# One stage for gates and output projection with resident weights, and expert token lists from one-hot products

## The diff under test

Gate and out become one stage, tail. All 8 blocks of gate and branch weights are loaded into buffers of their own (wg, wbr, wbm). The units of the token quarters 0 and 1 come first, block by block; then those of quarters 2 and 3, and between them three output tiles for every four units, until 12 are done; the last four follow. MT has three buffers of 512 tokens. The branch results are loaded by quarters, the router product is made tile by tile into a bank of its own, and the other banks form one ring of seven.

The scatter of token numbers, its table and its constant are gone. In experts every assignment's list and place in it are computed on VectorE. Place becomes a one-hot row of 128 (64 operations on GpSimd), and list becomes two scaled one-hot rows of 96 (128 operations on VectorE); 64 matmuls add their products up to the token numbers. The first four expert weight gathers are issued before the GpSimd operations.

```diff
-        self.tokd = nc.dram_tensor("tokd", [32 * CAP, 1], I32, kind="Internal").ap()
...
+        m = Mem(nc, "g", mix0, hi)
+        self.MT = [m.new(f"MT{i}", 4096, BF16) for i in range(3)]
+        self.yrw = [m.new(f"yrw{i}", 2048, BF16) for i in range(2)]
+        self.yml = [m.new(f"yml{i}", 2048, BF16) for i in range(2)]
+        self.wg = [[m.new(f"wg{k}_{j}", 1024, BF16) for j in range(8)] for k in range(2)]
+        self.wbr = [m.new(f"wbr{j}", 512, BF16) for j in range(8)]
+        self.wbm = [m.new(f"wbm{j}", 512, BF16) for j in range(8)]
...
+        self.g_xT = [m.new(f"xT{i}", 1024, F32) for i in range(2)]
...
+        self.R_t = Ring("t", B[0:7])
+        self.R_l = Ring("l", B[7:8])
...
-    STAGES = [(b, s) for b in range(NB) for s in ("norm", "lat", "mix", "gate", "out")] + [(0, "experts"), (0, "final")]
+    STAGES = [(b, s) for b in range(NB) for s in ("norm", "lat", "mix", "tail")] + [(0, "experts"), (0, "final")]
...
+    def tail_order(self):
+
+        for j in range(8):
+            for tt in range(2):
+                yield "gate", 2 * j + tt, j, tt
+        done = 0
+        for u in range(16):
+            yield "gate", 16 + u, u % 8, 2 + u // 8
+            while done < (u + 1) * 3 // 4:
+                yield "out", done, 0, 0
+                done += 1
+        for i in range(done, 22):
+            yield "out", i, 0, 0
+
+    def sp_tail(self, e, b):
+        dma, at = self.T.dma, self.T.at
+
+        def branches(tt):
             sl = slice(tt * 512, (tt + 1) * 512)
-            e.now.dma_start(out=self.yrw[:].rearrange("p (c t) -> p c t", c=4)[:, :, sl], in_=self.yrd.rearrange("(c p) t -> p c t", p=128)[:, :, sl]).then_inc(*self.T.dma(f"y_in{tt}"))
-            e.now.dma_start(out=self.yml[:].rearrange("p (c t) -> p c t", c=4)[:, :, sl], in_=self.ymd.rearrange("(c p) t -> p c t", p=128)[:, :, sl]).then_inc(*self.T.dma(f"y_in{tt}", ("yin", b, tt)))
-
-    def pool_gate(self, e, b):
+            e.now.dma_start(out=self.yrw[tt % 2][:].rearrange("p (c t) -> p c t", c=4), in_=self.yrd.rearrange("(c p) t -> p c t", p=128)[:, :, sl]).then_inc(*dma(f"y_in{tt}"))
+            e.now.dma_start(out=self.yml[tt % 2][:].rearrange("p (c t) -> p c t", c=4), in_=self.ymd.rearrange("(c p) t -> p c t", p=128)[:, :, sl]).then_inc(*dma(f"y_in{tt}", ("yin", b, tt)))
+
+        branches(0)
+        branches(1)
...
+    def pool_tail(self, e, b):
         dma, at = self.T.dma, self.T.at
         for j in range(8):
...
+            e.now.dma_start(out=self.wg[0][j][:].rearrange("p (c n) -> p c n", c=8), in_=self.win[:, :, GRW0 + j * 128:GRW0 + (j + 1) * 128]).then_inc(*dma(f"w_gate{j}"))
...
+    def pe_tail(self, e, b):
+        inc, at, R = self.T.inc, self.T.at, self.R_t
+        hTv = self.hT[:].rearrange("p (q c t) -> p q c t", q=4, c=8)
+        for kind, n, j, tt in self.tail_order():
+            if kind == "out":
+                self.pe_out(e, b, n)
+                continue
+            yrv = self.yrw[tt % 2][:].rearrange("p (c t) -> p c t", c=4)
+            ymv = self.yml[tt % 2][:].rearrange("p (c t) -> p c t", c=4)
             e.wait_ge(*at("w_gate", b, j))
-            for tt in range(4):
-                sl = slice(tt * 512, (tt + 1) * 512)
-                for k in range(2):
-                    w = self.wg[k][p][:].rearrange("p (c n) -> p c n", c=8)
-                    pt = self.take(e, R, ("g", k, b, j, tt))
-                    for c in range(8):
-                        ins = e.on(e.eng.matmul(out=pt[:, :], lhsT=w[:, c, :], rhs=hTv[:, c, sl], start=c == 0, stop=c == 7))
-                    ins.then_inc(*inc("gate_pe", ("g", k, b, j, tt)))
-                w = self.wbr[p][:].rearrange("p (c n) -> p c n", c=4)
-                if j == 0:
-                    e.wait_ge(*at("yin", b, tt))
-                pt = self.take(e, R, ("b1", b, j, tt))
-                for c in range(4):
-                    ins = e.on(e.eng.matmul(out=pt[:, :], lhsT=w[:, c, :], rhs=yrv[:, c, sl], start=c == 0, stop=c == 3))
-                ins.then_inc(*inc("gate_pe", ("b1", b, j, tt)))
-                w = self.wbm[p][:].rearrange("p (c n) -> p c n", c=4)
-                pt = self.take(e, R, ("b2", b, j, tt))
-                for c in range(4):
-                    ins = e.on(e.eng.matmul(out=pt[:, :], lhsT=w[:, c, :], rhs=ymv[:, c, sl], start=c == 0, stop=c == 3))
-                ins.then_inc(*inc("gate_pe", ("b2", b, j, tt)))
-
-    def act_gate(self, e, b):
-        inc, at, R = self.T.inc, self.T.at, self.R_all
-        MTv = self.MT[:].rearrange("p (c t) -> p c t", c=8)
-
-        def half(n):
-            j, tt = n // 4, n % 4
+            for k in range(2):
+                w = self.wg[k][j][:].rearrange("p (c n) -> p c n", c=8)
+                pt = self.take(e, R, ("g", k, b, j, tt))
+                for c in range(8):
+                    ins = e.on(e.eng.matmul(out=pt[:, :], lhsT=w[:, c, :], rhs=hTv[:, tt, c, :], start=c == 0, stop=c == 7))
+                ins.then_inc(*inc("gate_pe", ("g", k, b, j, tt)))
...
+    def act_tail(self, e, b):
+        inc, at, R = self.T.inc, self.T.at, self.R_t
+        last = None
+
+        def half(n, j, tt):
+            if tt == 3 and j == 0:
+                e.wait_ge(*at("wo", b * 16 + 3, 1))
             e.wait_ge(*at("gs", b, n))
-            e.on(e.eng.activation(out=MTv[:, j, tt * 512:(tt + 1) * 512], in_=self.g_t[0][n % 2][:], func=AF.Copy, scale=0.5)).then_inc(*inc("gate_act", ("MT", b, n)))
-
-        for n in range(32):
-            j, tt = n // 4, n % 4
+            e.on(e.eng.activation(out=self.MT[tt % 3][:, j * 512:(j + 1) * 512], in_=self.g_t[0][n % 2][:], func=AF.Copy, scale=0.5)).then_inc(*inc("gate_act", ("MT", b, n)))
+
+        for kind, n, j, tt in self.tail_order():
+            if kind == "out":
+                if n == 12:
+                    half(*last)
+                self.act_out(e, b, n)
+                continue
             for k in range(2):
                 e.wait_ge(*at("g", k, b, j, tt))
                 if k == 0 and n >= 2:
                     e.wait_ge(*at("MT", b, n - 2))
-                e.on(e.eng.activation(out=self.g_t[k][n % 2][:], in_=R.bank(("g", k, b, j, tt))[:, :], func=AF.Tanh, scale=0.5)).then_inc(*inc("gate_act", ("th", k, b, n), ("free", "all", ("g", k, b, j, tt))))
-            if n:
-                half(n - 1)
-        half(31)
-
-    def dve_gate(self, v, b):
-        inc, at, R = self.T.inc, self.T.at, self.R_all
-        for n in range(32):
-            j, tt = n // 4, n % 4
+                e.on(e.eng.activation(out=self.g_t[k][n % 2][:], in_=R.bank(("g", k, b, j, tt))[:, :], func=AF.Tanh, scale=0.5)).then_inc(*inc("gate_act", ("th", k, b, n), ("free", "t", ("g", k, b, j, tt))))
+            if last:
+                half(*last)
+            last = (n, j, tt)
...
+    def dve_tail(self, v, b):
+        inc, at, R = self.T.inc, self.T.at, self.R_t
+        for kind, n, j, tt in self.tail_order():
+            if kind == "out":
+                if n == 0:
+                    self.dve_router(v, b)
+                self.dve_out(v, b, n)
+                continue
...
+    def pe_out(self, e, b, i):
+        inc, at, R = self.T.inc, self.T.at, self.R_t
         wov = self.wo[:].rearrange("p (c n) -> p c n", c=8)
         wrt = self.wrt[:].rearrange("p (c n) -> p c n", c=8)
         ident = self.c["ident"]
-        e.wait_ge(*at("w_out", b))
-        for i in range(21):
-            if i < 16:
-                g = b * 16 + i
-                for half in range(2):
-                    pt = self.take(e, R, ("wo", g, half))
-                    for c in range(8):
-                        ins = e.on(e.eng.matmul(out=pt[:, :], lhsT=MTv[:, c, i * 128:(i + 1) * 128], rhs=wov[:, c, half * 512:(half + 1) * 512], start=c == 0, stop=c == 7))
-                    ins.then_inc(*inc("out_pe", ("wo", g, half)))
-            if 1 <= i < 17:
-                g = b * 16 + i - 1
-                e.wait_ge(*at("acc", g))
-                for k in range(2):
-                    pt = self.take(e, R, ("x1T", g, k))
-                    for q in range(4):
-                        c = k * 4 + q
-                        ins = e.on(e.eng.transpose(out=pt[:, q * 128:(q + 1) * 128], in_=self.g_acc[(i - 1) % 4][:, c * 128:(c + 1) * 128], identity=ident[:]))
-                    ins.then_inc(*inc("out_pe", ("x1T", g, k)))
-            if i >= 5 and (i - 5) % 4 == 0 and i < 21:
-                q = (i - 5) // 4
-                if q < 4:
-                    G = b * 4 + q
-                    xT = self.g_xT[q % 2][:].rearrange("p (c t) -> p c t", c=8)
-                    pt = self.take(e, R, ("lgT", G))
-                    if q == 0:
-                        e.wait_ge(*at("wrtg", b))
-                    e.wait_ge(*at("x1Tc", b * 16 + 4 * q + 3, 1))
-                    for c in range(8):
-                        ins = e.on(e.eng.matmul(out=pt[0:36, :], lhsT=wrt[:, c, :], rhs=xT[:, c, :], start=c == 0, stop=c == 7))
```

(176 more changed lines are left out.)

252 lines of the change are left out of this document (127 added, 125 removed).

## What the kernel has to compute

```
h = rmsnorm(x)                                   # x: 16 x 2048 x 1024
cols = h @ w_in                                  # RWKV columns, latent columns, 2 x 1024 gate columns
y_rw  = rwkv7_mix(cols[:, :1792])                # 512 wide
y_mla = mla_mix(cols[:, 1792:2464])              # 512 wide
merged = sigmoid(gate_rw) * (y_rw @ w_branch_rw) + sigmoid(gate_mla) * (y_mla @ w_branch_mla)
x = x + merged @ w_out
h2 = rmsnorm(x)
group = argmax(h2 @ w_group + b)                 # 4 groups of 8 experts
two best experts of 8 in that group, with weights
x = x + sum_k weight_k * (silu(h2 @ w_g[e_k]) * (h2 @ w_u[e_k])) @ w_down[e_k]     # 32 experts, width 256
out = rmsnorm(x)
```

## The kernel as it stood

| what | value |
|---|---|
| median of 3 runs | 3060.34 us (3045.57 to 3222.47) |
| time of the profiled execution | 3029.41 us |
| its span, slowest core / range over the cores | 3027.9 us / 2977.5 to 3027.9 us |
| TensorE busy, mean granted clock of that core | 2137.9 us (71%), 0.885 |
| ScalarE / VectorE / GpSimd busy | 1555.5 / 1458.3 / 746.8 us |
| DMA packets, of them under 512 B | 233428, 111176 |
| software DMA queue / hardware DMA queue, share of 16 engines | 28.2% / 23.4% |

### One profiled run, no edit

One profiled execution on the slowest core, in us unless ns is written; L12 is line 12 of the kernel. 1 busy time (PEld: TensorE's weight loads), 2 busy tenths in 40 slices (PEclk: granted clock), 3 DMA queues, 4 the chain that ended last, 5 costly groups with the idle time before them and its releaser, 6 DMA issues.

```text
span 3027.9 us, 56184 instructions; the slowest of 8 cores (2977.5 to 3027.9 us)
## 1 busy us (share of the span) xinstructions
PE 2137.9 (71%) x22823; PEld 1078.8 (36%) x22823; DVE 1458.3 (48%) x2666; ACT 1555.5 (51%) x3050; POOL 746.8 (25%) x1011
## 2 busy tenths in 40 slices
PE   1887777777859984188777777786999318888800
PEld 1333444444424441133344444442444104444400
DVE  3454555555524353255455555552435333334478
ACT  2437777777833241243777777783334104444533
POOL 0002223322111012100222322211101144445254
PEclk9999899999979997599989999998999659999955
DMA  8443325323244488645333532325358749766599
GB/s 179 80 131 79 68 65 83 72 62 67 59 86 39 74 181 82 154 77 140 73 66 65 83 72 62 66 59 91 34 86 176 75 171 305 255 228 218 197 281 350
DMA packets 233428, 362.69 MB, mean 120 GB/s; under 512 B 111176, under 2 KB 177224, under 8 KB 226896
## 3 DMA queue, kind: packets, MB, share of 16 engines
q0 software_dynamic: 120608, 174.69, 28.2%
q1 hardware_dynamic: 112560, 184.39, 23.4%
HBM read 441.31 MB, written 149.19 MB: 195 GB/s over the span
## 4 chain that ended last, share of the span: by engine, by line
PE 46%; ACT 18%; DMA 14%; DVE 11%; issue 6%; another core or an unknown queue 2%; SPq 1%; POOLq 1%; POOL 1%; DVEq 0%; ACTq 0%
PE ps L1626 7%; PE ps L757 5%; ACT r_ePT L1568 4%; PE ps L2008 4%; PE ps L1545 3%; DMA g_x<-x 3%; PE ps L1302 3%; DMA a_x<-x 3%; DMA e_XA<-x1s 2%; DMA e_W<-wbf,e_WI 2%; PE ps L2031 2%; PE ps L1557 2%; PE ps L1638 2%; PE ps L1633 2%
## 5 line engine op out<-in xcount | busy, mean ns | idle before, releaser
L1568 ACT ACTIVATE r_ePT<-ps 128x512 bf16<-128x512 f32 (+3 forms) x640 | 318.0, 540 | 211.6 <-PE ps L1545 119.9
L1626 PE MATMUL ps<-p_hT,g_wg 128*128 128x512 bf16 x1024 | 235.3, 383 | 54.7 <-DMA g_wbm<-w_bml 54.7
L1545 PE MATMUL ps<-r_QT,r_KT 128*128 128x512 bf16 (+3 forms) x640 | 236.1, 374 | 36.0 <-ACT r_PT L1045 16.5
L1557 PE MATMUL ps<-r_ePT,r_V 128*128 128x512 bf16 (+3 forms) x640 | 233.4, 367 | 7.9 <-DVE ro_ym L1589 4.2
L2008 PE MATMUL ps<-e_W,e_XT 128*128 128x512 bf16 x760 | 186.9, 390 | 48.7 <-DMA e_W<-wbf,e_WI 27.8
L1656 ACT ACTIVATE g_t<-ps 128x512 f32<-128x512 f32 x128 | 76.4, 597 | 267.1 <-PE ps L1626 267.1
L757 PE MATMUL ps<-p_hT,r_wrkv 128*128 128x512 bf16 x768 | 207.5, 419 | 4.0 <-DVE r_zk L1155 3.8
L1669 DVE SCALAR_TENSOR_TENSOR g_t<-g_t,ps 128x512 f32<-128x512 f32 x128 | 88.1, 688 | 252.5 <-PE ps L1633 241.2
L684 POOL TENSOR_TENSOR r_S<-r_tmp,r_GC 128x128 f32<-128x128 f32 x128 | 64.4, 503 | 492.2 <-DVE r_tmp L1226 470.3
L2142 DVE CAST e_Y<-ps 128x512 bf16<-128x512 f32 x95 | 65.7, 691 | 210.3 <-PE ps L2031 93.9
L1626 PEld LDWEIGHTS ps<-p_hT,g_wg 128*128 128x128 bf16 x1024 | 100.9, 99 | 179.0 <-issue 60.8
(11 more groups left out here) (326 smaller groups left out, 5380.0 us busy)
## 6 DMA issues: line engine op xcount, KB each, us to landing
wbf<-w_all POOLq DMA_DIRECT2D x32, 1536.0 KB, 10.9
ysd<-e_Y SPq DMA_DIRECT2D x95, 256.0 KB
a_x<-x SPq DMA_DIRECT2D x32, 512.0 KB, 5.9
g_x<-x SPq DMA_DIRECT2D x32, 512.0 KB
x1s<-o_acc SPq DMA_DIRECT2D x32, 512.0 KB
e_XA<-x1s SPq DMA_DIRECT2D x32, 512.0 KB
out<-f_OT SPq DMA_DIRECT2D x32, 512.0 KB
qd<-m_Qs SPq DMA_DIRECT2D x64, 128.0 KB, 2.1
```

What stands on the lines that cost most here:

```text
L1545: ins = e.on(e.eng.matmul(out=pt[:, c0:512], lhsT=self.KTm[:, kb * 128:(kb + 1) * 128], rhs=self.QT[(h * 4 + qt) % 3][:, c0:512], start=Tr ...
L1557: e.on(e.eng.matmul(out=po[:, c0:512], lhsT=V[:, kb, h % 2 * 64:h % 2 * 64 + 128], rhs=self.PT[n % NPT][:, c0:512], start=kb == 0, stop=kb ...
L1568: e.on(e.eng.activation(out=self.PT[n % NPT][:, c0:512], in_=RS.bank(("s", b, n))[:, c0:512], func=AF.Exp, scale=ATT_SCALE)).then_inc(*inc ...
L1626: ins = e.on(e.eng.matmul(out=pt[:, :], lhsT=w[:, c, :], rhs=hTv[:, c, sl], start=c == 0, stop=c == 7))
```

## Measured

Run time went down by 4.1%.

| | before | changed |
|---|---|---|
| median of all runs, us | 3052.95 (4 runs, from 3034.12) | 2979.40 (4 runs, from 2916.02) |
| span of the slowest core in the profile, us | 3027.9 | 2914.5 |
| TensorE busy / DMA packets | 2137.9 us / 233428 | 2130.6 us / 230056 |

The ratio to the kernel before (changed time over time before) is 0.9588, with a 95% interval of 0.9514 to 0.9661: 4.1% faster.

What follows compares the result with a forecast made beforehand. TensorE was taken to bound gate, and scatter-slowed loads and stores the later part of out. 88 us from two tails less 10 us at the handover gave 78 us off 3045 us, about 2965 us, range 2915 to 3020.

Steps and rivals of the forecast that it cites:

- The gain: Whole kernel: 88 us from the two tails less 10 us lost at the handover, 78 us off 3045 us.
- the scatters slow the other transfers: Out from 1100 us on: loads and stores slowed by the scatters, DMA queues 0.76 busy at only 72 GB/s.
- one stage fills out's gaps with gate's matmuls: Tail: merging removes gate's border with out and fills out's gaps, where TensorE works 62.66 us of 140.
- The length of tail: Tail, per sequence: about 332 us against 376 us before, a gain of 44 us.
- weight wait: Start of tail: the initial 22 us wait for weights stays; later blocks land faster than they are used.
- router chain: End of tail: about 25 us for the router's chain behind the last tile.
- The stalls: Tail: 15 us where the interleaved ScalarE and VectorE streams hold up the banks.
- the two tails: Gate and out as one stage, both sequences: 88 us gained, 44 us each, the end of the last scatters included.
- The handover: Start of experts: lists some 40 us after the plan, about 30 us given back, 10 us of loss.
- The lists came: Experts: token lists forecast some 40 us after the plan, from one-hot operations and a few small steps.
- GpSimd's operation: Experts' one-hot tables: 64 GpSimd operations at up to 0.5 us, 32 us beside VectorE's 128.
- the 30 forecast: Handover to experts: the replaced steps and the weights now fetched ahead give back about 30 us.

## Review

### Why the prediction was right, and where its reasons were not

The time was right: 2965 us forecast, 2979.4 us measured, inside 2915 to 3020, and faster by over 2%. That the two lie so close is partly luck: the measured median is the middle between executions of 2927.85 and 3030.96 us, and three executions took 2916 to 2928 us, at the lower end of the range. The gain was sized too small: by the ratio 0.9588 the 3045 us from which the forecast started become 2920 us, 125 us less and not 78. (In the profiled executions the slowest core gained 113 us, 3027.9 to 2914.5, and the medians of the stages add up to about 101.) Several steps were off, partly in opposite directions.

**The main cause.** The kernel is faster because it no longer scatters token numbers to DRAM in 4-byte words. With the token lists made from one-hot products and no scatter, but gate and out left as two stages, the ratio to the kernel before was already 0.9645 (0.9554 to 0.9735), and gate and out fell from 372.9 to 316.6 us for the first sequence; the whole change reached 0.9588 (0.9514 to 0.9661) and 307.2 us. The two ratios do not differ clearly. The merge of the two stages alone, with the scatters kept, took 3028.99 and 3037.74 us, beside 3029.94 to 3061.33 us of the kernel before.

**That the scatters slow the other transfers** was read rightly, from the later part of out, where the DMA engines were 0.76 busy for only 72 GB/s. The runs bear it out: the other queue moved 86 GB/s per full share of the engines beside scatters, 342 without, and 349 with 4-byte reads of the same number and form in their place. The Trainium skill, page "DMA: Bandwidth & Descriptors", section Specifications, puts the least size for line rate at 512 B and says that below it the DMA does read-modify-write. The runs agree in that the writes alone do harm; they don't show the mechanism, and that other transfers are held up with them is seen here only in the rows.

**That one stage fills out's gaps with gate's matmuls** was the step that failed. It was summed as if it paid by itself, in one term with the scatters. It came from reading 62.66 us of TensorE work in out's last 140 us as a stretch full of gaps. There were hardly any: 48.17 of these us lie in the first 59 us, up to the last output matmul, and between its output matmuls TensorE was idle for 3.0 to 16.7 us on the eight cores. The idle time stood behind the last output matmul, 74.1 us in the median of the cores, where slowed loads and stores held up the last tiles and their routing, and where no gate unit was left to run. Taking the scatters out alone made these 74.1 us 26.9; merging the stages alone left 78.1. With both parts of the change, a tail in which 12 of 16 tiles have no gate units beside them was no slower than the interleaved one (303.5 us against 307.2, ratio 0.9580).

On top of the one-hot lists the merge brought 9.4 and 8.0 us a sequence. It is not the interleaving: from the first gate matmul to the last output matmul it took 266.5 us, against 266.8 with two stages. The part behind fell from 26.9 to 20.1 us, as the router product is now made tile by tile and the last one takes 1.94 us, where with two stages one for four tiles took 9.40; the wait for the first weights differed by 2.7 us. No run changed the router product alone.

**The length of tail** was forecast as 332 us, from 22 us of weight wait, 270 of TensorE, 15 of stalls and 25 of router chain; it was 306 us on the slowest core: 20 us of wait, 265.5 us from the first gate matmul (868.0) to the end of the last output matmul (1133.5), and 20 us of chain. The stalls did not come: TensorE was busy for 150.00 of 150 us in the interleaved part. So the two tails gave 121.5 us (65.7 + 55.8) and not 88. The size of the sum was about right without its reason: the kernel before needed 271.8 us for the same matmuls too.

**The handover**, the part from the start of experts to its first product, was forecast 10 us dearer; experts as a whole became 29.4 us longer (+32.0 to the first product, -2.6 after it). The lists came 48 us after the last step of the plan that both kernels share (2315.1 to 2363.4 us), and not 40. Most of the error is GpSimd's operation: taken at up to 0.5 us from another of its operations, it took 0.58 us, 37 us for 64 in place of 32. And 19 us came back of the 30 forecast: 5 for the table read, 11 because the first weights were there, and 2.6 after the first product.

**Left out** of the forecast was the start: without the clearing of the table in DRAM the first squares came 14.4 us sooner, of which norm, still waiting for its loads, lost 7.0 again. With the table kept, in the merge alone, the start took 45.0 us, and in every kernel without it 28.9 to 30.1. The tails gave 33.5 us more than forecast and experts took 19.4 us more, so the two errors partly cancel.

### What to carry to other kernels

Look at GB/s, DMA share and packet sizes together. Many gigabytes at a full share look like a bandwidth limit. Few at a full share can be the queue's own small packets, as with the gate weights here (110 GB/s at 0.98, nearly all packets under 512 B). With large packets it points to a disturbance, and its source can be a queue that itself fills 1%. Keep scatters of single words to DRAM out of stages that stream, or build such lists on chip; here lists that came 43 us later, once, replaced a loss of 48 to 56 us in each of two sequences. And before gaps are filled with other work, look where they are and what opens them: a low busy share over 140 us was here a dense part and a long end, which other work inside the stage does not shorten.

### What the runs showed of the hardware

- Indirect writes of 4 bytes to DRAM (512 packets in 95 us, 1.2% of DMA time) cut what the other queue moves per share of the engines to a quarter (86 against 342 to 362 GB/s). On core 5 of the kernel before the share had reached 1.00 by 1098 to 1102 us, ahead of that core's own first scatter at 1106.5 us, while on three other cores, each on its own clock, the first ones stood at 1094.7 to 1097.4 us. This hints at a place that the cores share; no run here tells it apart.
- A stage that issued 32 scatters waited at its end, at GpSimd's queue, for 22.1 and 13.6 us in the kernel before and 42.5 us in the first tail of the merge alone (core 5 each time, some 6 us of issuing the last five included). For as many gathers of the same size it was 10.8 us. From 1190 to 1224 us of the 42.5 the core had no DMA packet in its records.
- GpSimd held up VectorE and was not held up itself: two VectorE operations (0.42 us alone) took as long as one of GpSimd, 0.58 us. The Trainium skill, page "SBUF — State Buffer", section "SBUF: two separate sides", describes a port pair that the two engines share as an exclusive lock for the whole instruction, for some forms of VectorE operations: the one that comes second is blocked. The run agrees in that they don't run freely beside each other. It differs in two things: the loss fell on VectorE alone, and a round of one GpSimd and two VectorE operations took 0.58 us, where operations that shut each other out whole would need 1.0 us (0.42 + 0.58).
